# Eight staging buffers for the tokens in the projection, and a new order of the first token and weight loads

## The diff under test

The own tokens get eight staging buffers for six: the two new ones lie where `hTb` lies later. Block 1 is asked for whole as soon as unit 0 has landed (before: two quarters after unit 1, the other two with the program's first step). GpSimd asks for unit 2 only when the second quarter of block 1 has landed, and for unit 3 when its fourth has. SyncE waits for unit 2, then asks for two quarters of block 2, waits for unit 3, and asks for the other two; only then does it come to the stores of the items. ScalarE squares block 1 ahead of the results of items 0 and 1, and the sum and root of block 1 follow item 3 (before: item 6). Blocks 3 and 4 and the first Fourier weights are asked for at other items, with waits that fit eight buffers.

```diff
--- before.py
+++ after.py
@@ -131,12 +131,12 @@
 ODD_DONE = [R0[j] + 8 for j in range(4)]
 
 
-X_FROM = {1: 2, 2: 8, 3: 16, 4: 25, 5: R0[0], 6: R0[1], 7: R0[2], 8: R0[3], 9: R0[3] + 9}
-X_SQUARES = {X_FROM[b] + i: 16 * b + 4 * i for b in X_FROM for i in range(4)}
-X_ROOT = {X_FROM[b] + 4: b for b in X_FROM}
-
-X_LOADS = {0: [(1, 2), (1, 3), (2, 0), (2, 1)], 8: [(2, 2), (2, 3), (3, 0), (3, 1)],
-           16: [(3, 2), (3, 3)], 22: [(4, 0), (4, 1)], 24: [(4, 2), (4, 3)],
+X_FROM = {1: 0, 2: 8, 3: 16, 4: 25, 5: R0[0], 6: R0[1], 7: R0[2], 8: R0[3], 9: R0[3] + 9}
+X_SQUARES = {X_FROM[b] + i: [16 * b + 4 * i] for b in X_FROM for i in range(4)}
+X_SQUARES.update({0: [16, 20, 24], 1: [28], 2: [], 3: []})
+X_ROOT = {X_FROM[b] + (3 if b == 1 else 4): b for b in X_FROM}
+
+X_LOADS = {8: [(3, 0), (3, 1)], 10: [(3, 2), (3, 3)], 17: [(4, 0), (4, 1)], 19: [(4, 2), (4, 3)],
            38: [(5, 0), (5, 1)], 40: [(5, 2), (5, 3)]}
 for _j in range(4):
     X_LOADS[R0[_j] + 9] = [(6 + _j, 0), (6 + _j, 1)]
@@ -145,20 +145,20 @@
 X_LOADS[R0[3] + 7] = [(9, 0), (9, 1)]
 X_LOADS[R0[3] + 8] = [(9, 2), (9, 3)]
 
-WU_LOADS = {18: 0, 32: 1, 33: 2, 35: 3}
+WU_LOADS = {22: 0, 32: 1, 33: 2, 35: 3}
 WU_STAGE = [(4, 5), (0, 1), (2, 3), (4, 5)]
 
 FOLD_OWN_AT = {R0[j] - 11 + 3 * q: (j, q) for j in range(4) for q in range(4)}
 
 
 def x_slot(n):
-    return n % 6 if n < 16 else n % NXQ
+    return n % 8 if n < 16 else n % NXQ
 
 
 def stage_loads():
 
 
-    counts = [0] * 6
+    counts = [0] * 8
     value = {}
 
     def put(key, slot):
@@ -338,13 +338,15 @@
             wbf = SB(sA, "wbf", [128, NW, 16, 256], BF16)
             ot = SBn(sA, "ot", NO, [128, 512], BF16)
             with ExitStack() as s2:
+                with ExitStack() as s3:
+                    xq_top = SBn(s3, "xq_t", 2, [128, 4, 512], F32)
                 hTb = SB(s2, "hTb", [128, 16, 512], BF16)
                 with ExitStack() as s3:
                     xq_odd = SBn(s3, "xq_", 2, [128, 4, 512], F32)
                 Fd = SB(s2, "Fd", [128, 16, 512], BF16)
                 with ExitStack() as s3:
                     tP, tM, tQ, tR, tT = SBn(s3, "t", 5, [128, 4, 256], BF16)
-                    xq = SBn(s3, "xq", NXQ, [128, 4, 512], F32) + xq_odd
+                    xq = SBn(s3, "xq", NXQ, [128, 4, 512], F32) + xq_odd + xq_top
                     sqb = SBn(s3, "sqb", NSQ, [128, 512], F32)
                     xacc = SBn(s3, "xacc", 2, [128, 512], F32)
                     onesf = SB(s3, "onesf", [128, 128], F32)
@@ -418,7 +420,7 @@
                 py = PSn(s2, "py", 4, [128, 512], F32)
 
         d_c = sem("d_c")
-        d_xq = [sem("d_xq%d" % i) for i in range(6)]
+        d_xq = [sem("d_xq%d" % i) for i in range(8)]
         d_w = [sem("d_w%d" % i) for i in range(NW)]
         d_wn = sem("d_wn")
         d_rope = sem("d_rope")
@@ -509,10 +511,8 @@
 
         def sp_load_x(h, block, quarter):
             n = 4 * block + quarter
-            if 6 <= n < 16:
-                h.wait_ge(s_h, n - 6 + 1)
-            elif 16 <= n < 20:
-                h.wait_ge(s_h, n - 4 + 1)
+            if 8 <= n < 20:
+                h.wait_ge(s_h, n - 8 + 1)
             elif 20 <= n < 24:
                 h.wait_ge(s_wu, 2 if n < 22 else 3)
             elif n >= 24:
@@ -523,7 +523,7 @@
         def sp_load_wu(h, r):
 
             if r == 0:
-                h.wait_ge(s_h, 12)
+                h.wait_ge(s_h, 14)
             elif r < 3:
                 h.wait_ge(s_h, 16 + 2 * r)
             else:
@@ -635,9 +635,15 @@
             h.dma_start(out=sgn[:], in_=sgn_d).then_inc(d_c, 16)
             h.dma_start(out=onesf[:], in_=onesf_d).then_inc(d_c, 16)
             h.dma_start(out=g16[:], in_=rms_g).then_inc(d_c, 16)
-            h.wait_ge(d_w[1], 16)
-            sp_load_x(h, 1, 0)
-            sp_load_x(h, 1, 1)
+            h.wait_ge(d_w[0], 16)
+            for quarter in range(4):
+                sp_load_x(h, 1, quarter)
+            h.wait_ge(d_w[2], 16)
+            sp_load_x(h, 2, 0)
+            sp_load_x(h, 2, 1)
+            h.wait_ge(d_w[3], 16)
+            sp_load_x(h, 2, 2)
+            sp_load_x(h, 2, 3)
             sp_proj(h)
 
             h.wait_ge(s_acc, N_IT)
@@ -749,8 +755,11 @@
             h.wait_ge(d_xq[2], 16)
             pool_load_unit(h, 0)
             h.wait_ge(d_xq[3], 16)
-            for u in range(1, 4):
-                pool_load_unit(h, u)
+            pool_load_unit(h, 1)
+            h.wait_ge(d_xq[5], 16)
+            pool_load_unit(h, 2)
+            h.wait_ge(d_xq[7], 16)
+            pool_load_unit(h, 3)
             h.memset(zs[:], 0.0)
             for t in (tP, tM, tQ, tR):
                 m = h.memset(t[:], 0.0)
@@ -904,6 +913,7 @@
         def pe_proj(h):
             pe_x_sum(h, 0)
             pe_first_items(h)
+            pe_x_sum(h, X_ROOT[NA - 1])
             for n in range(NA, N_IT + 2):
                 if n < N_IT:
                     if ITEMS[n].unit is None:
@@ -1143,8 +1153,9 @@
             for n in range(N_IT + 1):
                 if n < N_IT:
                     if n in X_SQUARES:
-                        for m in range(4):
-                            act_x_square(h, X_SQUARES[n] + m)
+                        for first in X_SQUARES[n]:
+                            for m in range(first, first + 4):
+                                act_x_square(h, m)
                     if n == FIRST_QK:
                         h.wait_ge(s_h, 4 * N_XB)
                     act_item(h, ITEMS[n])
```

## The program it belongs to

```python
def _layer(x, rms_gain, w_in, q_norm_gain, k_norm_gain, w_fourier, w_out):
    B, S, _ = x.shape
    h = _rmsnorm(x, rms_gain)
    proj = jnp.einsum('bsd,de->bse', h, w_in)
    A, F = ATTN_WIDTH, FOURIER_WIDTH
    q, k, v, g_a, u_f, g_f = jnp.split(proj, [A, 2 * A, 3 * A, 4 * A, 4 * A + F], axis=-1)
    q = _partial_rope(_rmsnorm(q.reshape(B, S, N_HEADS, HEAD_DIM), q_norm_gain))
    k = _partial_rope(_rmsnorm(k.reshape(B, S, N_HEADS, HEAD_DIM), k_norm_gain))
    v = v.reshape(B, S, N_HEADS, HEAD_DIM)
    attn = _dilated_attention(q, k, v).reshape(B, S, A)
    attn = attn * jax.nn.silu(g_a.astype(jnp.float32))
    four = _fourier_mix(u_f, w_fourier) * jax.nn.silu(g_f.astype(jnp.float32))
    mix = jnp.concatenate([attn, four], axis=-1).astype(x.dtype)
    return x + jnp.einsum('bse,ed->bsd', mix, w_out)
```

## Baseline

| | us |
|---|---|
| time, median of 3 runs | 1455.33 (1452.94 to 1455.75) |
| the profiled execution's own time | 1455.71 |
| its span, slowest core (core 5) | 1454.0 |
| spans of the 8 cores | 1438.9 to 1454.0 |
| TensorE busy | 1300.8 (89% of the span) |
| VectorE / ScalarE / GpSimd busy | 851.6 / 514.2 / 394.9 |
| TensorE in 0 to 150 us | 104.18 busy |

### Its profile

How to read it: one execution, slowest core, us unless ns; L and a number is a source line. 1 busy time by engine, 2 the same in 40 slices (tenths; PEclk the granted TensorE clock), 3 DMA queues, 4 the chain that set the end, 5 groups by cost and what they waited for, 6 DMA issues and landing times.

```text
span 1454.0 us, 22301 instructions; the slowest of 8 cores (1438.9 to 1454.0 us)
## 1 busy us (share of the span) xinstructions
PE 1300.8 (89%) x6838; PEld 630.9 (43%) x6838; DVE 851.6 (59%) x1056; ACT 514.2 (35%) x903; POOL 394.9 (27%) x286
## 2 busy tenths in 40 slices
PE   1789996998969693999999989979999988999998
PEld 0334442443434341444444434446666643444444
DVE  5367789676997952478885038876766625212121
ACT  3344411324233243344443143447877733000000
POOL 1000024021341300167775037763333320000000
PEclk9889998999989897999999999989999999999999
DMA  9966492060623349433334561126685599545545
GB/s 196 260 169 211 160 289 66 26 182 26 171 62 115 92 105 204 102 73 92 73 80 110 130 168 52 38 91 205 202 240 189 194 224 149 152 154 150 157 148 145
DMA packets 129971, 205.42 MB, mean 141 GB/s; under 512 B 9538, under 2 KB 99396, under 8 KB 119108
## 3 DMA queue, kind: packets, MB, share of 16 engines
q1 hardware_dynamic: 108708, 169.92, 37.7%
q0 software_dynamic: 21152, 34.10, 15.9%
HBM read 187.74 MB, written 50.33 MB: 164 GB/s over the span
## 4 chain that ended last, share of the span: by engine, by line
PE 65%; DVE 14%; DMA 9%; issue 4%; SPq 3%; ACT 2%; POOL 1%; DVEq 0%; ACTq 0%; POOLq 0%
PE ps_pacc L850 21%; PE ps_py L1091 15%; PE ps_pacc L846 10%; PE ps_pacc L895 7%; DMA sb_xq<-x_t 4%; PE ps_pnum L978 2%; PE ps_pden L980 2%; PE ps_psc L943 2%; PE ps_psc L939 2%; DMA VR<-sb_ot 2%; DMA sb_TB<-dft 2%; DVE sb_hTb L1232 1%; DVE sb_t L1270 1%; DVE sb_t L1269 1%; DVE sb_t L1271 1%
## 5 line engine op out<-in xcount | busy, mean ns | idle before, releaser
L850 PE MATMUL ps_pacc<-sb_hTa,sb_wbf 128*128 128x512 bf16 x2048 | 456.5, 381 | 7.3 <-DVE sb_ot L1334 7.3
L850 PEld LDWEIGHTS ps_pacc<-sb_hTa,sb_wbf 128*128 128x128 bf16 x2048 | 201.0, 98 | 252.6 <-issue 13.4
L1401 DVE TENSOR_TENSOR sb_yo<-ps_py,sb_xr 128x512 f32<-128x512 f32 x64 | 44.3, 692 | 180.1 <-PE ps_py L1091 149.1
L1219 DVE TENSOR_TENSOR sb_xacc<-sb_xacc,sb_sqb 128x512 f32<-128x512 f32 x140 | 99.8, 713 | 67.1 <-ACT sb_sqb L1105 54.9
L1185 ACT ACTIVATE sb_PT<-ps_psc 128x512 bf16<-128x512 f32 x192 | 111.0, 595 | 48.3 <-PE ps_psc L943 48.3
L746 POOL TENSOR_TENSOR sb_ot<-sb_t 64x512 bf16<-64x512 f32 x80 | 101.9, 1273 | 95.4 <-DVE sb_t L1346 95.0
L1091 PE MATMUL ps_py<-sb_wo,sb_mixA 128*128 128x512 bf16 x512 | 122.6, 383 | 3.1 <-DVE sb_mixF L1394 3.1
L1105 ACT ACTIVATE sb_sqb<-sb_xq 128x512 f32<-128x512 f32 x160 | 90.5, 626 | 96.2 <-DVE sb_xacc L1215 59.0
L710 POOL DMA_DIRECT2D sb_wbf<-w_in x24 | 13.5, 564 | 408.4 <-PE ps_pacc L850 263.8
L743 POOL TENSOR_TENSOR sb_t<-sb_ot,sb_cosT 64x512 f32<-64x512 bf16 x80 | 110.6, 1382 | 46.4 <-DVE sb_ot L1334 46.2
L1091 PE MATMUL ps_py<-sb_wo,sb_mixF 128*128 128x512 bf16 x512 | 121.0, 379 | 0.0
(11 more groups left out here) (124 smaller groups left out, 1862.0 us busy)
## 6 DMA issues: line engine op xcount, KB each, us to landing
sb_xq<-x_t SPq DMA_DIRECT2D x40, 1024.0 KB, 10.5
sb_wbf<-w_in POOLq DMA_DIRECT2D x24, 1024.0 KB, 12.1
sb_xr<-x_own SPq DMA_DIRECT2D x64, 256.0 KB, 3.6
y<-sb_yo SPq DMA_DIRECT2D x64, 256.0 KB, 3.2
VR<-sb_ot SPq DMA_DIRECT2D x64, 128.0 KB, 2.7
sb_xq<-w_u SPq DMA_DIRECT2D x8, 1024.0 KB, 10.3
KS<-sb_ot SPq DMA_DIRECT2D x64, 128.0 KB, 2.1
sb_kT<-KS SPq DMA_DIRECT2D x8, 1024.0 KB, 6.8
```

The costliest lines, as they stand in the source:

```text
L850: m = h.matmul(pacc[a][:], lhsT=wbf[:, sl, c, 128 * it.sub:128 * it.sub + 128], rhs=src[:, c, :], start=c == 0, stop=c == 15)
L1219: h.tensor_tensor(out=acc[:], in0=acc[:], in1=sqb[m % NSQ][:], op=ALU.add).then_inc(s_xh, 1)
```

## A guess before measuring

Loads bind TensorE's start: unit 3 at 69 to 72, then 41.6 us for items 4 to 15 plus 3, so item 15 at 114 to 117 against 114.2, most likely 1 us lost: 1456.5 us, range 1448 to 1463.

## Timing with the edit

The kernel needs nearly the same time, 0.37% less.

| | before | after |
|---|---|---|
| median time, us | 1454.49 | 1450.68 |
| ratio of the times | | 0.9963 (95% interval 0.9949 to 0.9976) |
| profiled execution: own time, span of the slowest core | 1455.71, 1454.0 | 1447.32, 1445.4 |
| spans of the 8 cores | 1438.9 to 1454.0 | 1430.9 to 1445.4 |

The medians count disturbed runs too, the ratios do not, and of the profile of the first experiment an undisturbed core is read. The ratio puts the change at 0.37% faster, 5.4 us (3.5 to 7.4 by its interval). The two profiled executions differ by 8.4 us, so some 3 us of that difference is the scatter between executions. The predicted 1456.5 us was on the wrong side; the time it named for the other side was 1450.

What follows compares the result with a forecast made beforehand.

Steps and rivals of the forecast that it cites:

- What bounds the start: At the start TensorE is bound by loads: dry after item 6 at about 61.4, dense again from 85.78 us.
- the sum's reference: End of item 15, last of block 1, in the kernel before: near 114.2 us, compared with 114 to 117 after.
- What the change moves: Start: the wait moves from block 1 to the weights; items 4 to 15 then take 41.6 us plus 3.
- When unit 3 lands: Weight loads at the start: unit 3, asked for after block 1 and beside block 2, lands at 69 to 72 us.
- The strongest other side: Start loads: queues carry both better, unit 3 at 64, item 15 at 109, time 1450 us; chance of faster 0.32.
- The risk of the held stores: Stores of items 0 to 4, held until unit 3 lands, queue behind block 2; items 9 on wait for banks; 1461 us.

Runs made afterwards that it cites:

- the first experiment: The changed kernel with the six staging buffers of before but the new load order; ratio 0.9970 to the kernel before, median 1449.79 us.

## Afterwards

### Why the prediction was wrong

**The main cause of the measured time.** The change took TensorE's wait for token block 1 away and put in its place a shorter one for weight unit 3, by having GpSimd's queue hold units 2 and 3 back behind block 1. With only that undone (units 1 to 3 asked for together again) the last quarter of block 1 landed at 64.7 us instead of 50.5, the 16 items of the first two blocks ended at 114.2 us instead of 106.7 (before the change: 114.3), and the ratio to the kernel before was 1.0012 instead of 0.9963. In that run the next unit, unit 4, also went out before block 1 had landed, at 51.2 us, and block 1's last quarter came 9 us behind its third, beside it; how much of the gain comes from unit 4 no run tells. The place of block 1's root is needed for it: with the squares and the root back behind items 2 to 6 the kernel was 0.62% slower than before, since the root then stands behind a result that waits for a store, and that store lands at 79.0 us. The two extra buffers are not: with six buffers and the new order the ratio was 0.9970 (0.9944 to 0.9995), and the 16 items ended at 106.0 us.

**What bounds the start: right.** The prediction had TensorE run dry after item 6, wait for block 1 and then run in step with its normalization, with the end of item 15 at 114.2 as the sum's reference. The trace of the kernel before shows all of it. The run with the units put back shows the wait for block 1 again, and then a dense run, as the root there stands ahead of item 4.

**What the change moves: right, and one size by luck.** It said the wait would move from block 1 to unit 3, that items 4 to 15 would then run without a break, in 41.6 + 3 = 44.6 us, and that the difference at item 15 would reach the end. Measured: TensorE's wait for unit 3 ends at 61.97, item 15 ends at 106.7, so 44.7 us. That the two agree to 0.1 us is luck: the 3 us were meant for the low clock, which cost 2.0, and the sum of block 2 between items 12 and 13, which the prediction left out, took 1.3. Item 32 begins 7.2 us earlier on the latest core, and the time is 5.4 us less (3.5 to 7.4).

**When unit 3 lands: wrong, and this is the step that failed.** The prediction had unit 1 at 40, unit 2 at 55, unit 3 at 69 to 72. They came at 34.9, 52.9 and 61.6. It took a rate from unit 4 of the kernel before, 15.5 us beside token loads, and gave it to each unit as if tokens and weights shared the engines from the moment both were asked for. The trace shows two things in its place.

The first is a head start. Block 1 was asked for at 27.56 us, when unit 1 had been running since 18.5; unit 1's queue alone moved packets till 31, the tokens' first ones came between 31 and 32, and unit 1 landed at 34.9, 0.5 us later than before. In the same way the first half of block 2, asked for at 53.02, 2 us behind unit 3, had its first packets at 56 to 57 us. In the stretch in which unit 3 ran, 53 to 62 us, the queues of the changed kernel (packets, MB, share of 16 engines) show what that leaves:

```profile
q0 software_dynamic: 151, 1.11, 75.6%
q1 hardware_dynamic: 67, 0.55, 19.6%
```

The second is that a unit that follows another in the same queue does not cost its whole time from asking to landing. Alone, units landed 6.8 us apart (units 1 and 2 of the kernel before, 34.4 and 41.2) and 7.4 us apart (units 0 and 1 of the changed kernel), less than the 8.4 us of the prediction. Beside tokens they landed 9.3 us apart (units 2 and 3 of the kernel before, 41.2 and 50.5). The 15.5 us of unit 4 were from asking to landing, with no unit ahead of it, and in the first 3 to 4 of them its queue moved no packet. The prediction put 14 to 17 us between the landings of units 2 and 3; it was 8.7.

Unit 3 was asked for at 51.0, where the prediction's sum needs about 55, and took 10.59 us, of which it stood 1.9 behind unit 2. With the first half of block 2 asked for right behind block 1, and so in the queue when units 2 and 3 came, unit 2 took 15.3 us, as the prediction's rate says, but unit 3 landed 9.7 us behind it, at 65.6, still short of 69, and item 15 ended 4.7 us later. So tokens that already stand in the queue make up 4.0 us of the miss of 7.4 to 10.4, and the rest fits the spacing: 9.7 us between the landings, where the prediction put 14 to 17. The prediction also had block 1 asked for at 26, 1.5 us too early.

Once both queues have packets at the engines they take turns: 58 packets of each from 50 to 54 us in the kernel with the early half of block 2, and 106 and 109 from 56 to 64 us in the kernel before. The weights' packets, which are converted on the way, take 67.3% of the engines' time for it in the first case and 64.6% in the second; whether the conversion is the reason no run shows. The Trainium skill, "DMA: Bandwidth & Descriptors", section "Queues, rings and completion order", says the same: each engine goes round-robin between the rows it has work for, a packet at a time. By that rule alone a unit is slowed as soon as tokens stand beside it; the runs agree for the stretch in which both have packets there, and show besides that the load that comes second needs some 3 to 4 us to get its first packet in.

**The strongest other side: named, and underrated.** It was that the queues carry both together better than taken, with unit 3 at 64, item 15 at 109 and 1450 us. Unit 3 came at 61.6, and the changed kernel took 1450.68 us; the chance given for faster was 0.32. The forecast took one measured rate for three loads whose timing differed from the one it came from; the spread of unit 3's landing should have reached down to what a unit takes alone, 55 + 8.4 = 63.4, and not have stopped at 69. The 9.3 us between units 2 and 3 of the kernel before, beside tokens, were in the same trace.

**The risk of the held stores: did not come, by less than half a microsecond.** The prediction feared that the stores of items 0 to 4, held behind unit 3, would leave TensorE without a free bank. The store of item 0 landed at about 80 us and ScalarE stood idle for 12.06 us over it. Item 9 needs the bank that the result of item 5 leaves; ScalarE had taken that result at 80.7 and TensorE came to item 9 at 81.1, so it went on through item 12 without a gap on the slowest core. On two other cores it waited about 0.5 us. So the store was nearly level with TensorE: one that landed a microsecond later would have been felt.

### What to carry to other kernels

When two streams of loads share the engines, price a load by what already has packets at the engines when it is asked for and by what stands ahead of it in its own queue, and not by one rate; for loads in a row count from landing to landing. Hold back the load that is needed later until the one needed first has landed, and ask for the next stream only behind the critical load. When an order of loads is changed, look at what the in-order engine between the data and the result waits for: here the root had to move ahead of results that wait for stores, or the gain turned into a loss of 0.62%. Extra buffers are to be tried without and with: here two of eight carried nothing.

### What the runs showed of the hardware

A load asked for while another queue was busy got its first packet through 3 to 4 us later (asked 27.56, first packets after 31; asked 53.02, after 56), and in that time the other queue had the engines to itself; the kernel's first load, with no other queue at work, was asked for at 1.05 and had its first packet at about 2.3. After that the queues took turns packet by packet (58 and 58 from 50 to 54 us), and the converting weight load took twice the engine time of the plain token load for it (67.3% to 33.9%). A unit of weights landed 6.8 to 7.4 us behind the one ahead of it when its queue had the engines to itself, and 9.2 to 9.7 us behind it beside token loads, where a unit with none ahead of it took 15.3 to 15.5 us from asking to landing.
